# Hybrid attention and FFN layer on eight cores: three tiles' values projected with the weights stationary, and the ring of loads and the modulation steps rearranged

**Trace summary.** How to read it: one execution, slowest core, us unless ns; L and a number is a source line. 1 busy time by engine, 2 the same in 40 slices (tenths; PEclk the granted TensorE clock), 3 DMA queues, 4 the chain that set the end, 5 groups by cost and what they waited for, 6 DMA issues and landing times.

```text
span 335.8 us, 4487 instructions; the slowest of 8 cores (325.8 to 335.8 us)
## 1 busy us (share of the span) xinstructions
PE 299.4 (89%) x1642; PEld 246.9 (74%) x1642; DVE 242.6 (72%) x405; ACT 182.6 (54%) x285; POOL 67.0 (20%) x125
## 2 busy tenths in 40 slices
PE   4766999998999973989999989978999999979993
PEld 1334888898999973979978967535788888968782
DVE  3569888999358535477779987554599989967782
ACT  3575557465332460234457867154877877735840
POOL 8731000030010000096764530020000000000001
PEclk9996999997599995899999999997999999979999
DMA  7999999999843799999772002796799999994001
GB/s 198 320 330 320 335 333 338 331 305 323 266 140 119 247 355 327 343 340 345 300 275 101 1 2 99 210 374 258 252 322 323 336 343 346 332 342 159 2 0 62
DMA packets 14056, 84.40 MB, mean 251 GB/s; under 512 B 1745, under 2 KB 2897, under 8 KB 4946
## 3 DMA queue, kind: packets, MB, share of 16 engines
q1 hardware_dynamic: 13970, 84.11, 73.9%
q0 software_dynamic: 64, 0.01, 0.0%
HBM read 83.59 MB, written 0.52 MB: 250 GB/s over the span
## 4 chain that ended last, share of the span: by engine, by line
PE 69%; DVE 10%; DMA 8%; issue 4%; ACT 3%; SPq 3%; POOL 1%; DVEq 0%; POOLq 0%; ACTq 0%
PE ps L1242 15%; PE ps L1244 14%; PE ps L1243 14%; DMA raw<-in_m 8%; PE ps L1361 7%; PE ps L1388 4%; PE ps L1425 3%; DVE raw L909 2%; PE ps L1467 2%; PE ps L1407 2%; PE ps L1406 2%; PE ps L1255 2%; PE ps L1468 2%; DVE prob L1112 1%; ACT whi L658 1%
## 5 line engine op out<-in xcount | busy, mean ns | idle before, releaser
L901 DVE TENSOR_TENSOR low<-raw,whi 128x2048 fp32r<-128x2048 f32 (+2 forms) x15 | 31.3, 2089 | 10.8 <-ACT whi L658 10.7
L658 ACT ACTIVATE whi<-raw 128x2048 fp32r<-128x2048 f32 (+2 forms) x15 | 26.3, 1752 | 14.1 <-PE ps L1244 14.1
L1361 PE MATMUL ps<-hown,raw 128*128 128x130 f32 (+1 forms) x224 | 29.3, 288 | 0.1
L1361 PEld LDWEIGHTS ps<-hown,raw 128*128 128x128 f32 x224 | 28.2, 202 | 0.8 <-issue 0.2
L796 ACT ACTIVATE prob<-prob,smin 128x64 f32<-128x64 f32 (+2 forms) x24 | 18.4, 767 | 17.2 <-DVE smin L1112 17.2
L804 ACT ACTIVATE pth<-ps 128x512 fp32r<-128x512 f32 (+2 forms) x32 | 17.2, 538 | 18.4 <-PE ps L1425 18.2
L1242 PE MATMUL ps<-whi,h2hi 128*128 128x512 f32 (+1 forms) x64 | 25.5, 399 | 0.0
L1244 PE MATMUL ps<-whi,h2lo 128*128 128x512 f32 (+1 forms) x64 | 24.1, 376 | 0.0
L1242 PE MATMUL ps<-whi,hhi 128*128 128x256 f32 (+2 forms) x72 | 22.9, 318 | 1.2 <-DVE KS L1026 1.2
L1406 PE MATMUL ps<-KS,qhi 128*128 128x512 f32 (+2 forms) x40 | 16.3, 417 | 8.2 <-DVE VC L1079 7.5
L1243 PE MATMUL ps<-low,hhi 128*128 128x256 f32 (+2 forms) x72 | 22.8, 317 | 0.0
(11 more groups left out here) (235 smaller groups left out, 839.8 us busy)
## 6 DMA issues: line engine op xcount, KB each, us to landing
raw<-in_m SPq DMA_DIRECT2D x23, 1024.0 KB, 13.0
raw<-in_gu SPq DMA_DIRECT2D x12, 1024.0 KB, 7.2
raw_kv<-in_gu SPq DMA_DIRECT2D x6, 1024.0 KB, 10.8
raw<-in_c SPq DMA_DIRECT2D x5, 1024.0 KB, 15.0
raw<-in_dn SPq DMA_DIRECT2D x5, 1024.0 KB, 11.7
xin<-in_x_ctx SPq DMA_DIRECT2D x8, 512.0 KB, 11.4
raw_cmp<-in_gu SPq DMA_DIRECT2D x4, 1024.0 KB, 10.4
raw_kv<-in_dn SPq DMA_DIRECT2D x3, 1024.0 KB, 11.6
```

The lines of the kernel that those rows point to most:

```text
L658: nc.scalar.activation(hi_block(n), raw_block(n), ACT.Copy).then_inc(w_hi, 1)
L901: nc.vector.tensor_tensor(lo_block(n), raw_block(n), hi_block(n).bitcast(F32), ALU.subtract).then_inc(w_lo, 1)
L1361: r = nc.tensor.matmul(dst, w[:, j % 2, k, :], hown[:, k, NCV - width:NCV], start=(k == 0), stop=(k == DT - 1))
```

**Timings so far.**

| | before |
|---|---|
| median of 3 runs | 336.65 us (336.46 to 337.19) |
| the profiled execution's own time | 337.65 us |
| its span, slowest core (core 0) | 335.8 us |
| spans of the eight cores | 325.8 to 335.8 us |
| PE / DVE / ACT busy | 89% / 72% / 54% |
| DMA | 84.40 MB, mean 251 GB/s |

**Reference program.**

```python
mod = (jax.nn.silu(c) @ w_mod[l] + b_mod[l])[:, None, :]
sh_m, sc_m, ga_m, sh_f, sc_f, ga_f = jnp.split(mod, 6, axis=-1)
h = rmsnorm(x, g_pre_mix[l]) * (1.0 + sc_m) + sh_m
u = h @ w_in[l]
u_conv, q, kv, gl = jnp.split(u, splits, axis=-1)
y_conv = rmsnorm(short_conv_mixer(u_conv, conv_w[l]), g_conv_out[l])
k_cmp, v_cmp, k_sel, v_sel, k_win, v_win = [a.reshape(B, S, N_KV, HEAD_DIM) for a in jnp.split(kv, 6, axis=-1)]
gates = jax.nn.sigmoid(gl.astype(jnp.float32)).astype(x.dtype).reshape(B, S, N_KV, HPG, 3)
y_attn = nsa_mixer(q, k_cmp, v_cmp, k_sel, v_sel, k_win, v_win, gates, ...)
y_attn = rmsnorm(y_attn, g_attn_out[l].reshape(N_KV, HPG, HEAD_DIM)).reshape(B, S, D_ATTN)
y = jnp.concatenate([y_conv, y_attn], axis=-1) @ w_out[l]
x = x + ga_m * rmsnorm(y, g_post_mix[l])
h = rmsnorm(x, g_pre_ffn[l]) * (1.0 + sc_f) + sh_f
f = (jax.nn.silu(h @ w_gate[l]) * (h @ w_up[l])) @ w_down[l]
x = x + ga_f * rmsnorm(f, g_post_ffn[l])
```

**Patch.** The values of the first three token tiles (which need only the 128 columns of the selected values) are one item `vt`: the weights are stationary, the 384 tokens move, and the result is transposed. VectorE copies it to SBUF, PE transposes it back in three 128x128 transposes into another bank (item `vs`), and the high and low parts are taken from there for all three tiles at once. The gate's item stands between the two. The other five tiles' values follow as before. The place of `kw` opens for `m25` 10 and is given back at the first of those transposes; that of `v` opens for `c` 0. The gain row and `x1` are loaded once the last value tile is done and not once the gate is. The modulation steps are distributed anew, and steps 24 and 25 leave the place between the query tiles for two slots at the start of attention.

```diff
-                                     {AT["kw", 0]: AT["c", 0], AT["v", 0]: AT["q", 0]})
+                                     {AT["kw", 0]: AT["m25", 10], AT["v", 0]: AT["c", 0]})
...
-ITEMS = [("kw", 0), ("kw", 1)] + [("v", t) for t in range(TT)] + [("gate", 0)] + [("q", j) for j in range(CT)]
+EARLY = TT - WIN_T
+ITEMS = [("kw", 0), ("kw", 1), ("vt", 0), ("gate", 0), ("vs", 0)] + [("v", t) for t in range(EARLY, TT)] + [("q", j) for j in range(CT)]
...
-MODS_GATE, LATE = 24, 26
-DSLOTS = (-4, -2, 0, 2, 4, 6)
+MODS_GATE, LATE = 24, 24
+DSLOTS = (-6, -4, -2, 0, 2, 3, 5, 6)
...
-MODS_BESIDE = (10, 12, 13, 14, 16, 17, 18, 20, 21, 22)
+MODS_BESIDE = (10, 12, 14, 15, 16, 18, 19, 21, 22, 23)
+MORE_BESIDE = (2, 3, 0, 1, 1, 1, 1, 1, 1, 1)
...
-                    sp.wait_ge(it_ps, ITEM["gate", 0] + 1)
+                    sp.wait_ge(it_ps, ITEM["v", TT - 1] + 1)
...
+                elif kind == "vs":
+                    v = bank[:, 0:EARLY * P].rearrange("p (t g d) -> p t g d", t=EARLY, g=N_KV)
+                    nc.scalar.activation(VSEL[:, 0:EARLY, :, 0:HD], v, ACT.Copy).then_inc(it_hi, 1)
...
+                elif kind == "vt":
+
+                    dve.wait_ge(it_ps, n + 1)
+                    nc.vector.tensor_copy(vt[:], bank[:, 0:EARLY * P]).then_inc(it_free, 1)
...
-            item_lo(("gate", 0))
             for j in range(CT):
                 item_lo(("q", j))
-                if j in (1, 2):
-                    mods_to(MODS_GATE + j)
...
-            for t in range(TT):
-                bank = item_start(("v", t))
-                w = 2 * P if t >= TT - WIN_T else P
-                toks = slice(t * P, (t + 1) * P)
-                for k in range(DT):
-                    r = three(bank[:, 0:w], hhi[:, k, toks], hlo[:, k, toks], vhi[:, k, 0:w], vlo[:, k, 0:w],
-                              k == 0, k == DT - 1)
-                r.then_inc(it_ps, 1)
+            bank = item_start(("vt", 0))
+            n_ = EARLY * P
+            for k in range(DT):
+                r = three(bank[:, 0:n_], vhi[:, k, 0:P], vlo[:, k, 0:P], hhi[:, k, 0:n_], hlo[:, k, 0:n_], k == 0,
+                          k == DT - 1)
+            r.then_inc(it_ps, 1)
...
+            bank = item_start(("vs", 0))
+            for t in range(EARLY):
+                r = nc.tensor.transpose(bank[:, t * P:(t + 1) * P], vt[:, t * P:(t + 1) * P], ident[:])
+                if t == 0:
+
+                    r.then_inc(w_done, 1)
+            r.then_inc(it_ps, 1)
...
-                        r.then_inc(w_done, 2)
+                        r.then_inc(w_done, 1)
```

More of the change, by code:

```diff
@@ L128, in mod_steps_before @@
     return sum({"m01": M01_STEPS, "m25": M25_STEPS}.get(k, 0) for k, _i, _w, _u in STREAM[:n])
-ITEMS = [("kw", 0), ("kw", 1)] + [("v", t) for t in range(TT)] + [("gate", 0)] + [("q", j) for j in range(CT)]
+EARLY = TT - WIN_T
+ITEMS = [("kw", 0), ("kw", 1), ("vt", 0), ("gate", 0), ("vs", 0)] + [("v", t) for t in range(EARLY, TT)] + [("q", j) for j in range(CT)]
 ITEM = {it: n for n, it in enumerate(ITEMS)}
 NITEMS = len(ITEMS)
+HI_NTH = {it: sum(m[0] not in ("gate", "vt") for m in ITEMS[:n + 1]) for n, it in enumerate(ITEMS)}
 VECS = [("c", DT), ("b_sh", DT), ("b_sc", DT), ("b_sh2", DT), ("b_sc2", DT), ("g1", DT), ("g2", DT), ("gc", CT), ("ga", CT), ("cw0", CT),
@@ L292, in build @@
         hown = sb("hown", [P, DT, NCV])
+        vt = sb("vt", [P, EARLY * P])
         def zone(*groups):
@@ L732, in item_hi @@
                 bank = ps[:, B_ITEM[n], :]
+                if kind == "vt":
+                    return
                 act.wait_ge(it_ps, n + 1)
@@ L761, in _ @@
                        for hf in range(2) for g in range(N_KV)])
-            for n, it in enumerate(ITEMS[:2 + TT]):
+            for it, parts in zip(ITEMS[:ITEM["q", 0]], MORE_BESIDE):
                 item_hi(it)
-                more.pop(0)()
-                if n < 2:
+                for _i in range(parts):
                     more.pop(0)()
@@ L776, in _ @@
                                      bias=pb[:, kv:kv + 1]).then_inc(gelu_ok, 1)
-            item_hi(("gate", 0))
             for j in range(CT):
@@ L1020, in item_lo @@
                 if kind in ("kw", "v"):
-                    dve.wait_ge(it_hi, n + 1)
+                    dve.wait_ge(it_hi, HI_NTH[it])
                     if kind == "kw":
@@ L1036, in item_lo @@
                     r.then_inc(it_free, 1)
+                elif kind == "vt":
+                    dve.wait_ge(it_ps, n + 1)
+                    nc.vector.tensor_copy(vt[:], bank[:, 0:EARLY * P]).then_inc(it_free, 1)
+                elif kind == "vs":
+                    dve.wait_ge(it_hi, HI_NTH[it])
+                    v = bank[:, 0:EARLY * P].rearrange("p (t g d) -> p t g d", t=EARLY, g=N_KV)
+                    nc.vector.tensor_tensor(VSEL[:, 0:EARLY, :, HD:P], v, VSEL[:, 0:EARLY, :, 0:HD].bitcast(F32),
+                                            ALU.subtract).then_inc(it_free, 1)
                 elif kind == "gate":
@@ L1047, in item_lo @@
                 elif kind == "q":
-                    dve.wait_ge(it_hi, 2 + TT + t + 1)
+                    dve.wait_ge(it_hi, HI_NTH[it])
                     for s in range(2):
@@ L1056, in item_lo @@
                     r.then_inc(it_free, 1)
-            for n, it in enumerate(ITEMS[:2 + TT]):
+            for n, it in enumerate(ITEMS[:ITEM["q", 0]]):
                 item_lo(it)
@@ L1332, in _ @@
             r.then_inc(it_ps, 1)
+            bank = item_start(("vs", 0))
[4 more added lines that the diff above has]
+            r.then_inc(it_ps, 1)
+            for t in range(EARLY, TT):
+                bank = item_start(("v", t))
+                w = 2 * P
+                toks = slice(t * P, (t + 1) * P)
+                for k in range(DT):
+                    r = three(bank[:, 0:w], hhi[:, k, toks], hlo[:, k, toks], vhi[:, k, 0:w], vlo[:, k, 0:w],
+                              k == 0, k == DT - 1)
+                r.then_inc(it_ps, 1)
             pe.wait_ge(cin_ok, 8)
```

**Estimate beforehand.** PE was taken as the bound where the change acts, and once a load. 9.5 us less for the values, 1 us back, and 7.5 us of standstill sum to 16; less 4, 12 remain: 324.5 us, range 319.5 to 331.

**After the run.**

| | before | after |
|---|---|---|
| median | 336.65 us (336.46 to 337.19) | 321.37 us (320.04 to 322.11) |
| the profiled execution's own time | 337.65 us | 320.04 us |
| its span, slowest core (core 0 in both) | 335.8 us | 318.3 us |
| spans of the eight cores | 325.8 to 335.8 us | 314.5 to 318.3 us |

Executions in which the cores of one die showed a lower clock than the others and which took some per cent longer, one of the four of the kernel before (349.81 us) and five of the six of the kernel with the steps alone further down, are left out of all times compared here.

A forecast was written before the change was run, and what follows sets the result against it.

The forecast's parts named there:

- The value product: First three tiles' values: 72 matmuls taking some 13.5 us become 24 of 384 columns taking 4.1 us, 9.5 us less.
- the price of turning it: After the turned value product: three transposes, the copy between and its waits give 1 us back.
- What of it was clock: First three tiles' values: matmuls start 0.22 us apart at granted clock 0.50; the first 24 at about half that distance.
- The standstill before attention: Before attention: PE's 7.5 us wait behind a modulation step on late block `m25` 12 goes away.
- The 4 us given back for late blocks and a crowded VectorE: Attention wants convolution blocks some 16 us earlier, loads move up about 13; VectorE's phase is shorter: 4 us back for both.
- The strongest way to the other side: Low clock through five wide tiles, PE waiting on each convolution block in attention: 338 us; slower overall had chance 0.04.

**Why the prediction was right.**

The forecast was 324.5 us, within 319.5 to 331; the time is 321.37 us. The main cause of the gain is that PE, which bounds this part, reaches and runs through attention earlier: on the slowest core its first attention matmul moved from 131.48 to 116.5 us. It comes from three parts. Taken out of the change one at a time, the ring places cost 5.7 us, the moved modulation steps 4.9 us and the turned value product 8.3 us of the 15.4 us. The last figure holds more than that part, since the gate's matmuls then stood directly ahead of the narrow ones. Of the two large misses below, one made the gain smaller than forecast and the other larger, so the nearness of the number is in part luck.

**The value product: right in kind, but the price of turning it was put 1.7 us too low.** The forecast took 72 narrow matmuls, most of them at half clock, as 13.5 us and the 24 wide ones as 4.1 us. They took 13.8 us (76.55 to 90.32) and 4.2 us (76.44 to 80.68). For the transposes, the copy and its waits it gave back 1 us. In fact 2.2 us pass from the first transpose at 83.28 to the next values at 85.53, 1.70 of them waiting for VectorE to free the gate's bank, and the five wide tiles took 0.5 us longer, as the clock dipped to 0.77 and 0.81 in the stretches behind: 2.7 us given back. So the start of the compression moved from 108.4 to 101.5 us, 6.9 us, and not by 8.5.

**What of it was clock: more than the forecast said.** At full clock the matmuls of 24 and of 128 columns started 0.11 us apart, those of 256 columns 0.12 us and those of 384 columns 0.18 us; at 0.50 those of 128 and of 256 columns both started 0.21 us apart. By the Trainium skill ("TensorE: Matmul & The Clock Gate", "LDWEIGHTS (loading the stationary operand)") a weight load takes about its columns over 1.2 in ns, an estimated 107 ns for 128; the trace agrees at full clock, with 0.11 us between starts at 24 and at 128 columns, and not at half clock, with 0.21 us. As 256 columns took hardly longer than 128, the narrow matmuls left about half of that rate unused at either clock. On three cores of the kernel before, which kept the full clock there, the compression started at 102.2 to 103.1 us already; the change brought them only to 100.5 to 101.5. Their spans still fell by 8.4 to 13.5 us, which owes nothing to the low clock of the value product. The others, with 10 us and more at 0.50 (1.2 GHz), started it at 106.1 to 108.4. With the early tiles merely widened to 256 columns in the kernel before, the clock stayed at 1.00 on all eight cores, with 99 instead of 56 matmuls from 80 to 92 us on the slowest core, and the kernel was 3.5 us faster (ratio 0.9897). The Trainium skill ("TensorE: Matmul & The Clock Gate", "Why this matters for your kernels") advises for thin matmuls to avoid waits for loads within a product or to pad, since otherwise the clock swings. Padding did keep the clock at 1.00 here, though PE had not been waiting before either: it was busy for 11.99 of the 12 us at 0.50. As the time is that of the slowest core, a clock that drops on some cores counts in full: the spans of the eight cores lay 10.0 us apart before (325.8 to 335.8) and 3.8 us after.

**The standstill before attention: right.** The forecast took away 7.5 us in which PE waited for the low part of the compressed values, behind a modulation step whose block had not landed. The wait is gone from the profile, and the stretch from the start of the compression to attention is 8.1 us shorter. Two parts of the change remove it: with the two modulation steps put back between the query tiles the wait was only 1.3 to 3.4 us, since the new ring places bring the step's block earlier.

**The 4 us given back for late blocks and a crowded VectorE: the term that missed.** The new ring places let the loads follow, and PE waits only 1.1 us for a convolution block; with the old places in the changed kernel it was 6.9 us on the slowest core, and the kernel took 328.33 us, 5.7 us more by the ratios. VectorE cost PE nothing new behind the start of the compression: the longest wait on it up to the convolution's end is 1.0 us, and was 1.2 apart from the standstill. The DMA engines were busy 0.96 of the time from 104 to 108 us, where they had stood still. On the other side the forecast left out that a standstill is paid twice: before, the clock stood at 0.50 from 130 to 134 us, after the 7.5 us of waiting, and without it the stretch from attention's first to the convolution's last matmul got 1.4 us shorter (37.3 to 35.9 us). When only the two modulation steps were put back into the changed kernel, the same showed within one profile: the slowest core waited 3.4 us before attention, ran at 0.50 from 120 to 124 us and took 37.8 us for that stretch; three cores that waited 1.3 to 1.6 us kept 1.00 and took 34.6 to 34.8. So nothing net was given back there. On the slowest core the stretches sum to 6.8 + 8.1 + 1.4 + 1.1 = 17.4 us of its 17.5. The last 1.1 us, in the rest of attention and the FFN (167.0 to 165.9 us), lie within the spread of the cores, 165.4 to 167.2 us before and 164.2 to 167.4 after; the clock from 250 to 310 us was 0.97 on that core before and 1.00 after.

**How the parts go together.** With only the steps moved, attention started at 123.2 us on one core, and PE then waited 5.4 us at the convolution's blocks; the one run that can be compared took 333.37 us, 3 to 6 us less than before. With only the value product turned and the gate moved, PE came to the compression 3.7 us earlier in the mean of the cores, but waited 8.4 us instead of 6.2 for the modulation step; 3.9 us were left. So part of what PE wins by one of them is waited away at a load or a step. That the parts need each other is not shown by the times: to the turned value product with its 3.9 us, the ring places add 6.6 us and the steps then 4.9, or the steps 5.8 and the ring places then 5.7, nearly the same in either order, with 2 to 3 us of uncertainty on each. The ring places alone were not tried.

**The strongest way to the other side** was a low clock through the five wide tiles and a wait at each convolution block, 338 us. The dip was there, at 0.5 us, and the wait at one block.

**What to carry to other kernels.**

When PE is bound by a chain of phases fed through a ring of loads, shorten the phase, free the places earlier and take the late consumer off the path; undoing any one here lost 4.9 us and more of 15.4. Look at the clock behind each standstill as well: what it costs can be more than the wait. Look at the granted clock wherever matmuls are narrow, even where PE shows as fully busy, and make the longer of the two operands the moving one, or simply widen the matmul. Read every core: a low clock on some of them sets the time of all.

**What the hardware showed that was not expected.**

PE was busy for 11.99 of the 12 us from 80 to 92 and its clock still stood at 0.50 on the slowest core, with 128 columns per matmul; with 256, all else as it was, it stood at 1.00 on all eight cores. In one profile the same narrow matmuls ran at 1.00 on three cores and at 0.50 for 10 us and more on five; with only the modulation steps moved it was one core and seven. On the three of the kernel before the dip came later, behind the gate's matmuls of 24 columns; this is core 1 of the kernel before:

```profile
80.00:84.00 4.00, 3.75 (x32) 3.65 (x33) 3.94 (x7) 1.99 (x4) 0.00 (x0) 1.00 0.99 309
84.00:88.00 4.00, 4.00 (x36) 4.00 (x36) 3.31 (x9) 2.15 (x5) 0.00 (x0) 1.00 1.05 324
...
104.00:108.00 4.00, 4.00 (x24) 4.00 (x23) 3.87 (x6) 0.00 (x0) 0.00 (x0) 0.57 0.90 322
```

What decides between the two on one core was not tried.
